# Samples' attention: first inputs fetched beside the prompt's attention, selection chain first, the joining in three steps, outputs copied beside the last values

**Trace summary.** One profiled execution on the slowest core, in us unless ns is written; L12 is line 12 of the kernel. 1 busy time (PEld: TensorE's weight loads), 2 busy tenths in 40 slices (PEclk: granted clock), 3 DMA queues, 4 the chain that ended last, 5 costly groups with the idle time before them and its releaser, 6 DMA issues. The chain is left out here.

```text
span 2724.4 us, 33494 instructions
## 1 busy us (share of the span) xinstructions
PE 2249.9 (83%) x12281; PEld 1492.3 (55%) x12281; DVE 1294.1 (48%) x2417; ACT 1096.4 (40%) x2137; POOL 214.9 (8%) x278
## 2 busy tenths in 40 slices
PE   5899998999989779949774797698599997868871
PEld 3677777888767654533221687444266664433320
DVE  4766666666557942231113422577555553431115
ACT  5677877787740331201002322255255552200002
POOL 1011101111000000000001000000211210000001
PEclk9999999999989779959997898689899998969886
DMA  7744443454430750089996712000377773359994
GB/s 239 265 190 192 192 189 157 184 213 183 171 109 36 96 215 16 16 327 420 425 425 249 267 34 80 1 1 1 150 265 264 254 270 131 153 215 426 425 425 160
DMA packets 109685, 546.94 MB, mean 201 GB/s; under 512 B 35472, under 2 KB 43664, under 8 KB 74576
## 3 DMA queue, kind: packets, MB, share of 16 engines
q1 hardware_dynamic: 73568, 294.34, 28.9%
q0 software_dynamic: 25664, 227.55, 21.7%
q10 hardware_dynamic: 10320, 23.26, 2.3%
HBM read 502.21 MB, written 46.97 MB: 202 GB/s over the span
## 5 line engine op out<-in xcount | busy, mean ns | idle before, releaser
L1800 ACT COPY cc_rows<-cc_bank 64x512 f32<-64x512 f32 x512 | 298.0, 582 | 168.9 <-PE cc_bank L1705 135.2
L1768 PE MATMUL cc_bank<-cc_hi,cc_w_hi 128*128 128x512 f32 x768 | 331.9, 432 | 4.2 <-ACT cc_hid L1818 4.2
L1258 PE MATMUL moe_bank<-arena 128*64 128x512 f32 x1024 | 255.7, 657 | 63.4 <-DMA arena<-in_moe_w_gate_up 60.5
L1768 PE MATMUL cc_bank<-cc_hi,cc_w_lo 128*128 128x512 f32 x768 | 306.2, 399 | 0.0
L1258 PEld LDWEIGHTS moe_bank<-arena 128*64 128x64 f32 x1024 | 83.4, 151 | 232.8 <-issue 154.7
L1705 PE MATMUL cc_bank<-all_ident,cc_raw 128*128 128x128 f32 x1024 | 159.6, 280 | 47.2 <-DMA cc_raw<-in_cache_cmp_kv,cc_idx 27.2
L1705 PEld LDWEIGHTS cc_bank<-all_ident,cc_raw 128*128 128x128 f32 x1024 | 129.3, 144 | 87.5 <-issue 57.7
L1768 PEld LDWEIGHTS cc_bank<-cc_hi,cc_w_lo 128*128 128x128 f32 x768 | 146.5, 191 | 34.9
L1768 PEld LDWEIGHTS cc_bank<-cc_hi,cc_w_hi 128*128 128x128 f32 x768 | 147.5, 192 | 31.8 <-issue 11.2
L1310 DVE TENSOR_TENSOR arena<-arena,moe_bank 128x256 f32<-128x256 f32 x32 | 13.5, 421 | 307.3 <-ACT arena L1326 307.3
L1768 PE MATMUL cc_bank<-cc_lo_a,cc_w_hi 128*128 128x512 f32 x384 | 152.0, 396 | 0.0
(11 more groups left out here) (476 smaller groups left out, 4193.4 us busy)
## 6 DMA issues: line engine op xcount, KB each, us to landing
arena<-in_moe_w_gate_up SPq DMA_DIRECT2D x64, 2048.0 KB, 36.1
arena<-in_moe_w_down SPq DMA_DIRECT2D x64, 1024.0 KB, 39.1
y_rows<-arena ACTq DMA_DIRECT2D x32, 512.0 KB, 8.9
arena<-in_cache_win_kv SPq DMA_DIRECT2D x8, 1024.0 KB
out_s_win<-in_cache_win_kv SPq DMA_DIRECT2D x8, 1008.0 KB
arena<-in_kv_w SPq DMA_DIRECT2D x3, 2048.0 KB, 13.3
y_rows<-cc_hid SPq DMA_DIRECT2D x1, 4352.0 KB, 44.2
arena<-in_b_w_qg SPq DMA_DIRECT2D x1, 4288.0 KB, 23.9
```

What stands on the lines that cost most here:

```text
L1258: ins = pe.matmul(BG[q][r, :], xgT[q][:, k, r], weights.gate_up[j % RING][e][:, k, :], start=(k == 0), stop=(k == KT - 1))
L1768: ins = pe.matmul(BM[n][:, :], w[:, var, sp_, P * m:P * m + P], (lo[r] if x is lo else x[:, r])[:, var, :, :], start=(sp_ == 0 and i == 0) ...
L1800: ins = nc.scalar.copy(dst, src)
```

**Timings so far.**

| what | value |
|---|---|
| median of 3 runs | 2723.19 us (2718.77 to 2724.69) |
| profiled execution | 2726.18 us, its span 2724.4 us |
| PE / DVE / ACT / POOL busy | 83% / 48% / 40% / 8% |
| end of the prompt's attention | 1941.88 us |
| first work of the samples' attention on TensorE | 1954.61 us |
| GpSimd L2732, L2734, L2737 (65x4096) | 3.54, 3.86, 3.85 us |
| DVE L3030, L3036 of the first sample / of the second | 3.18, 3.28 / 0.35, 0.28 us |
| DVE L3083 and L3084 (`combine`), one | 1.76, 2.79 us |
| step with the joining of the seventh sample (start of L2861 to the next) | 2260.16 to 2267.71 us |
| `turn` of eight transposes L2787, later / first after an idle stretch | 1.04 / 1.97 us |
| last values' end to the output product's start | 2282.83 to 2296.12 us |

**Computes.**

```python
def nsa_sample(x, kv_new, ckv, win_all, cache_slc_kv, page_table, w_qg, w_o):
    n_new = x.shape[1]
    past = page_table.shape[1] * cache_slc_kv.shape[1]
    total = past + n_new
    q, gates = query_side(x, w_qg)
    q_pos = past + jnp.arange(n_new)
    o_cmp, p_cmp = cmp_attend(q, q_pos, ckv)
    blk = select_blocks(p_cmp, q_pos, -(-total // SEL_BLOCK))
    tok = block_tokens(blk)
    rows = gather_paged(cache_slc_kv, page_table, kv_new[:, :, 1], tok)
    o_slc = slc_attend(q, q_pos, tok, rows[..., 0, :], rows[..., 1, :])
    n_win = win_all.shape[1]
    k_pos = past - (n_win - n_new) + jnp.arange(n_win)
    o_win = win_attend(q, q_pos, k_pos, win_all[:, :, 0], win_all[:, :, 1])
    return nsa_merge(o_cmp, o_slc, o_win, gates, w_o)
```

**Patch.** The queries' layout, the gates, the first compressed keys, the first window and the first gather move into the prompt's attention (other buffers for them; the mask matrix is kept once instead of four times and read four times over). The first sample's compressed scores and selection come before its first tile. `combine` is cut into `weigh` (step 3), `scale_outputs` (step 6) and `join` (step 8). The outputs of seven samples are transposed before the last values and copied by ScalarE; the last sample's are transposed apart. Buffers of the output product and the router move.

```diff
+def block_rows(nc, pool, v, made):
+
+    pool.memset(v, 1.0).then_inc(made, 1)
+    pool.wait_ge(made, 1)
+    pool.affine_select(out=v, in_=v, compare_op=ALU.is_ge, fill=0.0, base=15,
+                       pattern=[[-128, 8], [-1, P]], channel_multiplier=16).then_inc(made, 1)
+    pool.wait_ge(made, 2)
+    pool.affine_select(out=v, in_=v, compare_op=ALU.is_ge, fill=0.0, base=0,
+                       pattern=[[128, 8], [1, P]], channel_multiplier=-16).then_inc(made, 1)
+
+
+def prompt_attention(nc, A, R, ident, ckp, cvp, cm, cma, cm01, kt_s, oT, idx_slc, ck_dram, gate_dram, gs, early):
 
...
+            @block.gpsimd
+            def _(pool):
+                pool.indirect_dma_start(out=R(RAW_OFF[1], 2048), out_offset=None, in_=slc_rows(A),
+                                        in_offset=bass.IndirectOffsetOnAxis(ap=idx_slc[:, 0:1], axis=0)).then_inc(early.raw_in[1], 16)
+                pool.wait_ge(pv_done, 12)
+                pool.memset(qbd, 0.0).then_inc(zeroed, 1)
+                block_rows(nc, pool, R(BLOCKS_OFF, 8, P, dt=BF16)[0:65], made)
+                pool.wait_ge(made, 3)
+
+            @block.sync
+            def _(sp):
+                for b in range(DEC_B):
+                    src = gate_dram.rearrange("(b l) (h r) -> b h l r", b=DEC_B, r=3)[b]
+                    sp.dma_start(gs[:, b, :], src).then_inc(g_in, 16)
+                sp.dma_start(R(CK_OFF, 512), ck_dram[0:1].rearrange("o p n -> p (o n)")).then_inc(early.ck_in, 16)
+                sp.dma_start(R(RAW_OFF[0], 2048), window_rows(A, 0)).then_inc(early.win_in, 16)
+                sp.wait_ge(g_in, 16 * DEC_B)
+
...
+                    if u == NU - 8:
+                        act.wait_ge(zeroed, 1)
+                        for g in range(NKV):
+                            gp, g2 = g // 2, g % 2
+                            r = slice(64 * g2, 64 * g2 + 64)
+                            dst = qbd[r, :, gp, 32 * g:32 * g + 32].rearrange("p b (n l) -> p b n l", n=HPK)
+                            src = q[r, 4 * gp:4 * gp + 4, SEQ:TOK].rearrange("p n (b l) -> p b n l", b=DEC_B)
+                            nc.scalar.copy(dst, src)
...
-def sample_queries(nc, R, gate_dram, gs):
-
-    with Scope(nc, "sq") as s:
-        q, qbd = R(Q_OFF, 8, TOK), R(QBD_OFF, DEC_B, 2, P)
-        zeroed, done, g_in = s.sem("zeroed"), s.sem("done"), s.sem("g_in")
-        with nc.Block() as block:
-            @block.gpsimd
-            def _(pool):
-                pool.memset(qbd, 0.0).then_inc(zeroed, 1)
-
-            @block.vector
-            def _(v):
-                v.wait_ge(zeroed, 1)
-                for g in range(NKV):
-                    gp, g2 = g // 2, g % 2
-                    r = slice(64 * g2, 64 * g2 + 64)
-                    dst = qbd[r, :, gp, 32 * g:32 * g + 32].rearrange("p b (n l) -> p b n l", n=HPK)
-                    src = q[r, 4 * gp:4 * gp + 4, SEQ:TOK].rearrange("p n (b l) -> p b n l", b=DEC_B)
-                    v.tensor_copy(dst, src).then_inc(done, 1)
-
-            @block.sync
-            def _(sp):
-                for b in range(DEC_B):
-                    src = gate_dram.rearrange("(b l) (h r) -> b h l r", b=DEC_B, r=3)[b]
-                    sp.dma_start(gs[:, b, :], src).then_inc(g_in, 16)
-                sp.wait_ge(g_in, 16 * DEC_B)
-
-
-W67_OFF = OT_OFF - 2 * D
+W67_OFF = 41400
+BLOCKS_OFF, CK_OFF = W67_OFF + 2 * D, QBD_OFF + DEC_B * 2 * P
+RAW_OFF = [44096, 46144]
+
+
+def slc_rows(A):
+
+    return A["cache_slc_kv"].rearrange("n (i s) k g d -> (n i) (s k g d)", s=4)
+
+
+def window_rows(A, b):
+
+    return A["cache_win_kv"][b:b + 1].rearrange("o (p s) k g d -> p (o s k g d)", s=4)
+
+
...
-        raw = [place(4, 512) for _ in range(RAW)]
+        raw = [R(RAW_OFF[0], 4, 512), R(RAW_OFF[1], 4, 512)] + [place(4, 512) for _ in range(RAW - 2)]
...
-                for tile in range(1, RAW):
+                for tile in range(2, RAW):
                     gather(tile)
-                v = blocks[0:65]
-                pool.memset(v, 1.0).then_inc(made, 1)
-                pool.wait_ge(made, 1)
-                pool.affine_select(out=v, in_=v, compare_op=ALU.is_ge, fill=0.0, base=15,
-                                   pattern=[[-128, 8], [0, 4], [-1, P]], channel_multiplier=16).then_inc(made, 1)
-                pool.wait_ge(made, 2)
-                pool.affine_select(out=v, in_=v, compare_op=ALU.is_ge, fill=0.0, base=0,
-                                   pattern=[[128, 8], [0, 4], [1, P]], channel_multiplier=-16).then_inc(made, 1)
                 for tile in range(RAW, NB * DEC_B):
...
-                keys(0)
-                window(0)
...
-                        ins = pe.matmul(psS[tile % 2][:, :], selT[b % 2][0:65, :], blocks[0:65, i - 1, :], start=False, stop=True,
+                        ins = pe.matmul(psS[tile % 2][:, :], selT[b % 2][0:65, :], bc(blocks[0:65, i - 1:i, :], [65, 4, P]), start=False, stop=True,
...
+                compressed(0)
                 turn(0, 0)
-                compressed(0)
+                head_sums(0)
                 scores(0, 0)
                 turn(0, 1)
-                head_sums(0)
+                turn_p(0, 0)
+                turn(0, 2)
                 turn_selected(0)
                 for t, (b, i) in enumerate(steps):
-                    for n in ahead(t, 2):
+                    for n in ahead(t, 2) if t > 0 else []:
                         turn(*n)
                     for n in ahead(t, 1):
                         scores(*n)
@@ -2895,13 +2916,22 @@
                             turn_selected(b + 1)
                     if t > 0:
                         values(*steps[t - 1])
-                    turn_p(b, i)
+                        turn_p(b, i)
+                pe.wait_ge(ob_ready, DEC_B - 1)
+                for b in range(DEC_B - 1):
+                    ins = pe.transpose(psK[b // 4][:, P * (b % 4):P * (b % 4) + P], obs[:, b, :], ident[:, :])
+                ins.then_inc(ob_turned, 1)
                 values(*steps[-1])
 
                 pe.wait_ge(ob_ready, DEC_B)
-                for b in range(DEC_B):
-                    ins = pe.transpose(O[b // 4][:, P * (b % 4):P * (b % 4) + P], obs[:, b, :], ident[:, :])
-                ins.then_inc(ob_turned, 1)
+                pe.wait_ge(selT_ready, DEC_B)
+                pe.transpose(C[:, 0:P], obs[:, DEC_B - 1, :], ident[:, :]).then_inc(ob_turned, 1)
+
+            def to_output(copy, bank, cols, b, n, e, a):
+
+                r = slice(64 * e, 64 * e + 64)
+                src = bank[r, cols:cols + P * n].rearrange("p (b a e n l) -> p a e b n l", b=n, a=2, e=2, n=HPK)[:, a, e]
+                copy(oT[r, 4 * a:4 * a + 4, SEQ + 8 * b:SEQ + 8 * b + 8 * n].rearrange("p n (b l) -> p b n l", b=n), src)
 
             @block.scalar
             def _(act):
@@ -2968,10 +2998,11 @@
                     nc.scalar.copy(big[b % 2][:, 4 * group:4 * group + 4, :].rearrange("p j c -> p (j c)"),
                                    O[(3 * b + group) % 2][:, :]).then_inc(o_moved, 1)
 
+                compressed(0)
                 move_k(0, 0)
-                compressed(0)
                 exp(0, 0)
                 move_k(0, 1)
+                move_p(0, 0)
                 move_selected(0)
                 new_keys(0)
                 for t, (b, i) in enumerate(steps):
@@ -2979,7 +3010,8 @@
                         move_k(*n)
                     for n in ahead(t, 1):
                         exp(*n)
-                    move_p(b, i)
+                    if t > 0:
+                        move_p(b, i)
                     if b + 1 < DEC_B:
                         if i == 1:
                             compressed(b + 1)
@@ -2998,6 +3030,14 @@
                         move_o(b, 1)
                 move_o(DEC_B - 1, 2)
                 factors(DEC_B - 1)
+                act.wait_ge(ob_turned, 1)
+                for h, n in ((0, 4), (1, 3)):
+                    for e in range(2):
+                        for a in range(2):
+                            to_output(nc.scalar.copy, psK[h], 0, 4 * h, n, e, a)
+                act.wait_ge(ob_turned, 2)
+                for a in range(2):
+                    to_output(nc.scalar.copy, C, 0, DEC_B - 1, 1, 1, a)
 
...
-                def combine(b):
+                def weigh(b):
                     v.wait_ge(f_ready, b + 1)
                     v.wait_ge(e_ready, NB * b + NB)
                     v.wait_ge(n_ready, b + 1)
@@ -3078,21 +3118,26 @@
                     for c in (0, NB + 1):
                         v.tensor_scalar(w[:, c:c + 1], f[:, c:c + 1], cf[:, 1:2], None, ALU.mult)
                     link(v.tensor_copy(w[:, NB + 2:NB + 3], gs[:, b, 0:1]))
+
+                def scale_outputs(b):
                     v.wait_ge(o_moved, 3 * b + 3)
                     x = big[b % 2]
                     link(v.tensor_tensor(x, x, bc(w.unsqueeze(2), [P, NPIECE, P]), ALU.mult))
+
+                def join(b):
+                    x = big[b % 2]
```

(100 more changed lines are left out.)

**Effect.** Run time went down by 1.3%.

The kernel after takes 2686.53 us (median of 4 runs, 2682.51 to 2688.59), the kernel before 2720.98 us beside it (2716.94 to 2724.69): ratio 0.9869, 95% interval 0.9857 to 0.9881. Over nine runs on the experiments' chip the kernel before had a median of 2722.54 us. The profiled execution after has a span of 2684.8 us, 39.6 us under that of before.

The account below looks back on a forecast made before the run. The prediction took no engine to be full at the start and end, and TensorE in between except once per sample; 20 - 3 + 14 + 4 = 35 us off 2723.2 gave 2688 us, range 2677 to 2700.

Parts of the forecast that it names:

- The start: From the end of the prompt's attention to the first masked scores: 32.8 us before, about 12.5 after, 20 us less.
- the new chain: First sample's start, from compressed scores and selection to first tile's transposes and moves, starting at once: about 12.5 us.
- That GpSimd's mask passes held VectorE: Samples' start: two VectorE instructions of 3.18 and 3.28 us, 6 us together, end as GpSimd's 65x4096 mask passes end.
- The middle: Seven joinings cost 13.7 to 16 us; cut into 1.5, 1.76 and 2.79 us they nearly vanish: 14 us less.
- The end: Eight transposes and sixteen copies take 5.8 us, afterwards about 1, with last values delayed by 1: 4 us less.
- the seven transposes ahead of the last values: At the samples' end, seven transposes delay the last values by 1 us.
- What is given back: Losses set against the start's gain: 2 us for GpSimd and ScalarE work, 1 us for gathers, 3 in the sum.
- GpSimd and ScalarE beside the prompt's attention: GpSimd's memset (1.8) and mask work (2.8) beside nearly full VectorE, and ScalarE's 1.3 us of copies: 2 us lost.
- gathers with less lead: Samples' start: gathers that now have less lead cost 1 us.
- The sum: Terms over the changed stretches: 20 - 3 + 14 + 4 = 35 us off 2723.2, so 2688 us.
- The way to slower: Gathers stall TensorE's first steps, its clock stays low through the samples; with GpSimd holds 2731 us; slower over 0.2%: 0.02.

Follow-up runs that it names:

- the variant that waits for compressed keys: The kernel after, with its early GpSimd, DMA and ScalarE work in a block of its own between the prompt's and the samples' attention: 2690.65 us, ratio 0.9884.

**Why the prediction was right.**

The forecast was 2688 us, in a range of 2677 to 2700; 2686.53 us were measured. The ways in which the change was to gain are the ones that the runs show; several sizes were off, and partly cancelled. The main cause is the start of the samples' attention. From the last copy of the prompt's attention to the first sample's first values 39.5 us passed before and 15.9 us after, 23.6 of the 38.6 us that the changed stretches of the two traces give. Then come 13.9 us in the middle and 5.0 at the end, against 3.9 us lost in the prompt's attention.

- **The start, forecast at 20 us less; the trace shows 22.2 up to the first masked scores and 23.6 up to the first values.** The forecast gave the new chain 12.5 us, though the terms that it lists add up to 12.0; it took 10.65, partly because TensorE's first products ran at the full clock: the compressed scores took 0.65 us with a granted clock of 1.00 (1942 to 1946 us), in the kernel before 1.12 us with 0.50 (1954 to 1958 us, after 12.7 us without work). Runs that changed one part each give the shares. With only the mask made small in the kernel before, the kernel took 2715.7 us against 2722.5 (1.9 to 9.5 us less by the interval), since two VectorE instructions that took 3.18 and 3.28 us fell to 0.35 and 0.27; its first values came 6.4 us earlier. With the early work of the kernel after put back between the two attentions, its first values came 9.7 us later. With its old order of work put back they came 2.8 us later. If these shares add up, 4.7 of the 23.6 us remain, which were not isolated; 4.0 us of them agree with the wait for the window, which held the first product until 12.7 us after the prompt's attention in the kernel before, where the variant that waits for compressed keys began after 8.7 us. The kernel before, at the end of that wait (timeline of TensorE):

```profile
1954.61 1.97 PE L2787 MATMUL sa_bank<-all_ident,arena 128*128 128x128 f32 x8 [13.35 <-DMA arena<-in_cache_win_kv]
```

- **That GpSimd's mask passes held VectorE: right, and the second largest share of the start, after the early work.** In the kernel before, the scaling of one input ran from 1961.40 to 1964.58 and the addition of two from 1965.19 to 1968.47, each ending within 0.15 us of the end of a GpSimd pass of 3.9 us, while a reduction between them took its usual 0.42 us under such a pass (timeline of the kernel before):

```profile
1960.58 3.86 POOL L2734 TENSOR_SCALAR_AFFINE_SELECT arena<-arena 65x4096 bf16<-65x4096 bf16 x1
...
1964.51 3.85 POOL L2737 TENSOR_SCALAR_AFFINE_SELECT arena<-arena 65x4096 bf16<-65x4096 bf16 x1
1964.74 0.42 DVE L3034 TENSOR_REDUCE arena<-arena 128x64 f32<-128x256 f32 x1 [0.15 <-DVE arena L3030]
1965.19 3.28 DVE L3036 TENSOR_TENSOR arena<-arena 128x63 f32<-128x63 f32 x1
```

The Trainium skill, "SBUF — State Buffer", section "Who interferes with whom", says that a VectorE scaling in a two-port mode, or an operation with two SBUF inputs beside a GpSimd instruction that reads SBUF, shares a port pair with GpSimd, that whoever comes first keeps it for the whole instruction, and that a reduction never contends. By that rule the first two are held and the third is not; the trace agrees, with 3.18, 3.28 and 0.42 us.
- **The middle, forecast at 14 us less for cutting the joining: right, and a little more.** A step with the joining took 5.77 us for 3.82, because a key copy stood behind 4.5 us of work on VectorE and TensorE went idle for 1.77 us. Cut into pieces of at most 2.85 us it takes 3.82 again. With the joining whole in the kernel after the time was 2699.7 us, 13.2 more, and its seven joining steps took 13.8 us more. Between the traces of before and after these steps differ by 15.4 us, since one step of the kernel before, the seventh sample's, took 7.55 us with products at about twice their usual time; in the two other traces with the joining in one piece it took 5.9. The stretch as a whole got 13.9 us shorter, as 1.5 us were given back in it.
- **The end, forecast at 4 us less: 5.0.** The forecast took off 1 us for the seven transposes ahead of the last values; that term measured nothing. They take 0.93 us of TensorE, but lie where it had to wait for ScalarE's copies of the probabilities: from the turning of the last probabilities to the last values 1.1 us passed before and after.
- **What is given back, forecast at 3 us: the mis-sized term; it measured 5.4.** For GpSimd and ScalarE beside the prompt's attention the forecast took 2 us; the stage got 3.9 us longer. Of these, 1.4 are GpSimd's hold: VectorE's two scalings took 1.78 us for 0.88, the instruction before them 0.70 for 0.16, and the stage fell back by 1.4 us there. The other 2.5 us came behind VectorE's last reduction of the stage, where TensorE's granted clock was 0.72 over the last 12 us in place of 1.00. With GpSimd's work moved to the start of that stage both went, the stage took 233.7 us and not 237.6, and the single run 2678.3 us. ScalarE's 1.65 us of copies cost nothing. That the hold leads to the lower clock is not shown, and one trace speaks against it as the only cause: with no GpSimd work in that stage, in the kernel before with the small mask, the clock fell there too. For gathers with less lead the forecast took 1 us; the steps of the first sample were 1.5 us longer than in the variants that start 2.8 and 9.7 us later, 0.7 of it in the steps with gathered tiles and 0.8 in the wait for the second sample's window, which the forecast did not name.
- **The sum** of 35 us stands for 38.6 in the stretches (23.6 + 15.4 + 5.0 - 5.4). The medians differ by 34.5 us; the unchanged stages vary by several microseconds between executions, so that difference and the 38.6 us don't contradict each other. The forecast of the total is as near as it is partly by luck, as gains and losses were both taken too small.
- **The way to slower did not come.** In the first 34 us after the prompt's attention TensorE's granted clock was 0.95, against 0.62 before, and no wait for a gather that the trace names was over 0.51 us; that for the second sample's window, later, was 0.85 us.

**What to carry to other kernels.**

A serial chain at the head of a stage costs its full length once; look there for what merely has no input yet (fetch it beside the stage before) and for an instruction that takes ten times its later self (here GpSimd's passes held VectorE; a smaller mask alone won 6.8 us). An occasional long piece on an engine with slack is to be cut to that slack, as the neighbour waits for the longest uninterrupted piece and not for the share of busy time. Work moved beside another stage belongs where the engine that it can hold is waiting anyway: the same GpSimd work cost 1.4 us by its hold in the last third of the prompt's attention (3.9 us with the lower clock at the stage's end, whose link to it is open) and, in the one trace, nothing at its start.

**What the runs showed of the hardware.**

- TensorE's granted clock can fall to half at the end of a stage in one kernel and stay full in another, though the engine's work and its waits there are the same. In the three traces in which GpSimd held VectorE in the prompt's attention it fell some 50 us later (0.50, that is 1.2 GHz, from 1934 to 1938 us in the kernel after), and it fell there too in the kernel before with the small mask, without any such hold (0.50 from 1930 to 1934 us). In the other three traces it stayed full. Just before the fall TensorE had done eight transposes behind a wait of 1.8 us and had then waited 1.6 us, and in the traces without it just the same. The fall cost 2.4 to 3.9 us: eight transposes took 1.97 us for 1.09, the sixteen products behind them 5.2 to 6.7 us for 3.65. The kernel before with the small mask came out no longer (233.6 us) since it had been 2.8 us ahead, with a clock of 0.97 between 1770 and 1830 us where the kernel before had 0.87. So two executions of code that is equal up to there can lose the clock in different places and come out alike.
- Reading the 65x128 mask four times over by a repeated pattern, the bf16 product took 0.39 us, as the one that read 65x512 stored values.
